# A mixture-of-experts kernel: two kinds of matmul swap places in every second unit, and a one-hot matrix is transposed beside two other transposes

**Trace summary.** One profiled execution on the slowest core, in us unless ns is written; L12 is line 12 of the kernel. 1 busy time (PEld: TensorE's weight loads), 2 busy tenths in 40 slices (PEclk: granted clock), 3 DMA queues, 4 the chain that ended last, 5 costly groups with the idle time before them and its releaser, 6 DMA issues.

```text
span 1351.6 us, 21877 instructions
## 1 busy us (share of the span) xinstructions
PE 1312.9 (97%) x9801; PEld 740.4 (55%) x9801; DVE 341.6 (25%) x676; ACT 325.5 (24%) x699; POOL 0.2 (0%) x4
## 2 busy tenths in 40 slices
PE   6999899999999989999999999999999999999998
PEld 6787899997877633353443354344343344335333
DVE  5666555554676420001010001001001000000100
ACT  5675544444577300010010000001010001000100
POOL 0000000000000000000000000000000000000000
PEclk9999999999999989999999999999999999999999
DMA  9903354365510649999999999999999999999995
GB/s 364 389 37 125 128 186 155 125 231 193 186 64 1 249 155 375 354 362 396 401 409 408 402 409 408 402 409 384 404 403 409 408 402 408 409 401 408 379 403 221
DMA packets 126993, 417.73 MB, mean 309 GB/s; under 512 B 3376, under 2 KB 8112, under 8 KB 126768
## 3 DMA queue, kind: packets, MB, share of 16 engines
q1 hardware_dynamic: 126896, 416.29, 79.9%
HBM read 415.23 MB, written 1.05 MB: 308 GB/s over the span
## 4 chain that ended last, share of the span: by engine, by line
PE 92%; DVE 3%; ACT 3%; issue 1%; DMA 0%; DVEq 0%; SPq 0%; ACTq 0%
PE ps L823 30%; PE ps L805 15%; PE ps L830 10%; PE ps L507 7%; PE ps L508 7%; PE ps L509 7%; PE ps L814 5%; PE ps L849 2%; PE ps L489 1%; PE ps L905 1%; DVE scratch L1376 1%; PE ps L635 1%; ACT scratch L1029 1%; PE ps L772 1%; PE ps L762 1%
## 5 line engine op out<-in xcount | busy, mean ns | idle before, releaser
L823 PE MATMUL ps<-ring,xgT 128*64 128x512 f32 (+1 forms) x1536 | 313.5, 556 | 2.7 <-issue 2.7
L823 PEld LDWEIGHTS ps<-ring,xgT 128*64 128x64 f32 x1536 | 105.8, 138 | 179.4 <-issue 168.8
L1658 DVE TENSOR_TENSOR hT<-ps,hT 128x768 f32<-128x768 f32 (+3 forms) x32 | 24.6, 770 | 625.3 <-PE ps L830 457.5
L805 PE MATMUL ps<-ring,hidT 128*64 128x512 f32 x736 | 167.6, 597 | 0.0
L1484 DVE TENSOR_TENSOR d_lo<-ring,d_hi 128x1024 fp32r<-128x1024 f32 x82 | 100.3, 1224 | 95.0 <-ACT d_hi L1137 94.8
L1178 ACT ACTIVATE hidT<-ps 128x768 f32<-128x768 f32 (+3 forms) x32 | 21.1, 660 | 412.2 <-PE ps L849 412.2
L1137 ACT ACTIVATE d_hi<-ring 128x1024 fp32r<-128x1024 f32 x82 | 87.3, 1064 | 112.4 <-PE ps L509 112.4
L830 PE MATMUL ps<-ring,xgT 128*32 128x256 f32 (+1 forms) x1824 | 102.6, 367 | 0.0
L507 PE MATMUL ps<-hT_hi,d_hi 128*128 128x256 f32 x352 | 99.7, 283 | 1.0 <-DVE hT_lo L1264 1.0
L509 PE MATMUL ps<-hT_hi,d_lo 128*128 128x256 f32 x352 | 99.6, 283 | 0.0
L508 PE MATMUL ps<-hT_lo,d_hi 128*128 128x256 f32 x352 | 99.6, 283 | 0.0
(11 more groups left out here) (256 smaller groups left out, 1405.4 us busy)
## 6 DMA issues: line engine op xcount, KB each, us to landing
ring<-moe_d SPq DMA_DIRECT2D x46, 2048.0 KB, 17.6
ring<-moe_u SPq DMA_DIRECT2D x45, 2048.0 KB, 18.9
ring<-moe_g SPq DMA_DIRECT2D x41, 2048.0 KB, 19.2
more_ring<-moe_g SPq DMA_DIRECT2D x15, 2048.0 KB, 17.2
more_ring<-moe_u SPq DMA_DIRECT2D x11, 2048.0 KB, 17.3
more_ring<-moe_d SPq DMA_DIRECT2D x10, 2048.0 KB, 19.7
ring<-w_in SPq DMA_DIRECT2D x6, 2048.0 KB, 10.7
ring<-dense_g SPq DMA_DIRECT2D x5, 2048.0 KB, 7.7
```

Source lines behind the costliest of these rows:

```text
L805: ins = pe.matmul(ps[q * HALF:(q + 1) * HALF, 4, :], hidT[:, c // 2 % 2, x0:x0 + HALF], w[:, j * D + q * CH:j * D + (q + 1) * CH], start=c ...
L823: ins = pe.matmul(ps[q * HALF:(q + 1) * HALF, b0, 0:wide], xgT[:, k, 0:HALF], w[:, i * cols + q * wide:i * cols + (q + 1) * wide], start=k ...
L1658: nc.vector.tensor_tensor(hid[:, 0:w], ps_flat[:, 2 * CH:2 * CH + w], sig[:, 0:w], ALU.mult).then_inc(dve_done, dve_p.step((g, s, "hid", c)))
```

**Old kernel.**

- time, median of 3 runs: 1354.1 us (1353.79 to 1355.29)
- the profiled execution: 1353.37 us, span 1351.6 us
- granted TensorE clock, mean: 0.993
- TensorE matmul busy: 1312.9 us, 97% of the span
- VectorE, ScalarE busy: 25%, 24%
- HBM read: 415.23 MB, 308 GB/s over the span
- chain that ended last: PE 92%, DVE 3%, ACT 3%, issue 1%, DMA 0%
- halves of g and u, 1024 columns wide (L823): x1536 from `ring`, 313.5 us busy
- halves of d (L805), strips of g and u (L830), strips of d (L814), all from `ring`: 167.6, 102.6, 54.2 us busy

**Computes.**

```python
def swiglu(h, w_gate, w_up, w_down):
    return (jax.nn.silu(h @ w_gate) * (h @ w_up)) @ w_down

def moe_swiglu(h, router_w, w_gate, w_up, w_down):
    xf = h.reshape(N, D)                                  # N = 256, D = 1024
    top_logits, top_idx = lax.top_k((xf @ router_w), 2)
    gates = jax.nn.softmax(top_logits, axis=-1)
    ...                                                   # the rows of each expert are gathered into blocks
    ys = lax.map(expert_block, (xs, blk_e)).reshape(P, D) * slot_gate[:, None]
    return jnp.zeros((N, D)).at[slot_tok].add(ys)         # and scattered back with their gates
```

**Modification.** In big experts the order of the two groups becomes halves, strips in units of even number and strips, halves in those of odd number; units with the 512 columns wide g and u keep halves first. Both groups are rewritten as one function each, for all kinds of unit, with the same matmuls on the same operands. The separate `gates_T` is removed: two of the transposes of `pick_g` go with the transposes of the second slab of hidden activations (after unit 8), and two (where there is a second group of rows) with those of the third (after unit 14), into the upper half of PSUM bank 7. ScalarE copies them out in two parts, one behind each slab's copy. VectorE now overwrites `pick_g` for the next expert after the transposes of the third slab, and the gather waits for the copy of the second part.

```diff
@@ -795,42 +795,46 @@
                                 pe.wait_ge(dve_done, before(g, s, it, "hid", NGU - 1))
                                 pe.wait_ge(dve_done, at((g, s, "add", 3), it))
                     pe.wait_ge(*moe_loaded(g, s, n, it))
-                    if kind == "d":
-                        for j in range(CH // P):
-                            if c < NCH - 1:
-                                x0 = j * P + c % 2 * HALF
+                    cols, ks = (D, CH // P) if kind == "d" else (GU_COLS[c], UNIT // GU_COLS[c])
+                    wide, b0 = cols // HALVES, {"g": 0, "u": 2, "d": 4}[kind]
+
+                    def on_halves():
+                        for i in range(ks):
+                            first, last = i == 0 and (c if kind == "d" else h) == 0, i == ks - 1 and n == U_LAST[kind, c]
+                            if kind == "d":
+                                x0 = (i if c < NCH - 1 else i % 2) * P + (c % 2 if c < NCH - 1 else i // 2) * HALF
+                                x, last = hidT[:, c // 2 % 2, x0:x0 + HALF], last and c == NCH - 1
                             else:
-                                x0 = j % 2 * P + j // 2 * HALF
+                                x = xgT[:, h * ks + i, 0:HALF]
                             for q in range(HALVES):
-                                ins = pe.matmul(ps[q * HALF:(q + 1) * HALF, 4, :], hidT[:, c // 2 % 2, x0:x0 + HALF],
-                                                w[:, j * D + q * CH:j * D + (q + 1) * CH], start=c == 0 and j == 0,
-                                                stop=c == NCH - 1 and j == CH // P - 1, skip_group_check=True)
-                        for j in range(CH // P if nt == BIG else 0):
-                            if c < NCH - 1:
-                                x0 = (4 + j % 2) * P + (c % 2 * 2 + j // 2) * STRIP
+                                ins = pe.matmul(ps[q * HALF:(q + 1) * HALF, b0, 0:wide], x,
+                                                w[:, i * cols + q * wide:i * cols + (q + 1) * wide],
+                                                start=first, stop=last, skip_group_check=True)
+                        return ins
+
+                    def on_strips():
+                        b, c0 = divmod(wide, CH)
+                        for i in range(ks):
+                            first, last = i == 0 and (c if kind == "d" else h) == 0, i == ks - 1 and n == U_LAST[kind, c]
+                            if kind == "d":
+                                x0 = ((4 + i % 2) * P + (c % 2 * 2 + i // 2) * STRIP if c < NCH - 1 else 2 * P + i * STRIP)
+                                x, last = hidT[:, c // 2 % 2, x0:x0 + STRIP], last and c == NCH - 1
                             else:
-                                x0 = 2 * P + j * STRIP
+                                x = xgT[:, h * ks + i, HALF:HALF + STRIP]
                             for q in range(STRIPS):
-                                ins = pe.matmul(ps[q * STRIP:(q + 1) * STRIP, 5, 0:T], hidT[:, c // 2 % 2, x0:x0 + STRIP],
-                                                w[:, j * D + q * T:j * D + (q + 1) * T], start=c == 0 and j == 0,
-                                                stop=c == NCH - 1 and j == CH // P - 1, skip_group_check=True)
+                                ins = pe.matmul(ps[q * STRIP:(q + 1) * STRIP, b0 + b, c0:c0 + wide // 2], x,
+                                                w[:, i * cols + q * wide // 2:i * cols + (q + 1) * wide // 2],
+                                                start=first and c0 == 0, stop=last, skip_group_check=True)
+                        return ins
+
+                    if nt == LITTLE:
+                        ins = on_halves()
+                    elif n % 2 == 0 or cols == CH:
+                        on_halves()
+                        ins = on_strips()
                     else:
-                        cols, ks = GU_COLS[c], UNIT // GU_COLS[c]
-                        wide, b0 = cols // HALVES, 0 if kind == "g" else 2
-                        for i in range(ks):
-                            k = h * ks + i
-                            for q in range(HALVES):
-                                ins = pe.matmul(ps[q * HALF:(q + 1) * HALF, b0, 0:wide], xgT[:, k, 0:HALF],
-                                                w[:, i * cols + q * wide:i * cols + (q + 1) * wide],
-                                                start=k == 0, stop=k == KD - 1, skip_group_check=True)
-                        b, c0 = divmod(wide, CH)
-                        for i in range(ks if nt == BIG else 0):
-                            k = h * ks + i
-                            for q in range(STRIPS):
-                                ins = pe.matmul(ps[q * STRIP:(q + 1) * STRIP, b0 + b, c0:c0 + wide // 2],
-                                                xgT[:, k, HALF:HALF + STRIP],
-                                                w[:, i * cols + q * wide // 2:i * cols + (q + 1) * wide // 2],
-                                                start=k == 0 and c0 == 0, stop=k == KD - 1, skip_group_check=True)
+                        on_strips()
+                        ins = on_halves()
                     ins.then_inc(pe_done, pe_p.step((g, s, "unit", n)))
 
                 def hidden_T(s, it, c):
@@ -841,21 +845,16 @@
                     elif c == 1:
                         pe.wait_ge(act_done, at((g, s, "hidT", 0), it))
                     elif c == 2:
-                        pe.wait_ge(act_done, at((g, s, "pick_gT"), it))
+                        pe.wait_ge(act_done, at((g, s, "pick_gT", 0), it))
                     elif c == 3:
                         pe.wait_ge(act_done, at((g, s, "silu", c), it))
                     for j in range(strips(g, s) * wide // P):
                         b = j // 4 + (6 if c < NGU - 1 else 0)
                         ins = pe.transpose(ps[:, b, j % 4 * P:(j % 4 + 1) * P], hid[:, j * P:(j + 1) * P], ident)
+                    if 1 <= c <= groups(g, s):
+                        for a in range(TT):
+                            ins = pe.transpose(ps[:, 7, T + a * P:T + (a + 1) * P], pick_g[:, a, (c - 1) * P:c * P], ident)
                     ins.then_inc(pe_done, pe_p.step((g, s, "hid_T", c)))
-
-                def gates_T(s, it):
-                    pe.wait_ge(act_done, at((g, s, "hidT", 1), it))
-                    for t in range(groups(g, s)):
-                        for a in range(TT):
-                            j = t * TT + a
-                            ins = pe.transpose(ps[:, 6, j * P:(j + 1) * P], pick_g[:, a, t * P:(t + 1) * P], ident)
-                    ins.then_inc(pe_done, pe_p.step((g, s, "pick_g_T")))
 
                 def expert(s, it=None):
                     pe.wait_ge(act_done, at((g, s, "xgT_a")) if g == 0 else before(g, s, it, "xgT_a"))
@@ -867,10 +866,8 @@
                             scatter(strips_before(g, s)).then_inc(pe_done, pe_p.step((g, s, "scatter")))
                         if n in HID_T_AFTER:
                             hidden_T(s, it, HID_T_AFTER[n])
-                        if n == PICK_T_AFTER:
-                            gates_T(s, it)
                         if n == GATHER_AFTER and (g or s < NE - 1):
-                            pe.wait_ge(act_done, at((g, s, "hidT", 2), it))
+                            pe.wait_ge(act_done, at((g, s, "pick_gT", 1) if groups(g, s) == 2 else (g, s, "hidT", 2), it))
                             gather(s if g else s + 1, it)
                         if n == GATHER_AFTER + 1 and (g or s < NE - 1):
                             gathered_T(s if g else s + 1, it)
@@ -1177,11 +1174,9 @@
                         b0 = 6 * CH if c < NGU - 1 else 0
                         nc.scalar.activation(hidT[:, c % 2, 0:w], ps_flat[:, b0:b0 + w],
                                              ACT.Copy).then_inc(act_done, act_p.step((g, s, "hidT", c)))
-                        if c == 1:
-                            w = groups(g, s) * TT * P
-                            act.wait_ge(pe_done, at((g, s, "pick_g_T"), it))
-                            nc.scalar.activation(pick_gT[:, 0:w], ps_flat[:, 6 * CH:6 * CH + w],
-                                                 ACT.Copy).then_inc(act_done, act_p.step((g, s, "pick_gT")))
+                        if 1 <= c <= groups(g, s):
+                            nc.scalar.activation(pick_gT[:, (c - 1) * T:c * T], ps[:, 7, T:2 * T],
+                                                 ACT.Copy).then_inc(act_done, act_p.step((g, s, "pick_gT", c - 1)))
                     if g or s < NE - 1:
                         rows_out(s if g else s + 1, it)
 
@@ -1658,7 +1653,7 @@
                         nc.vector.tensor_tensor(hid[:, 0:w], ps_flat[:, 2 * CH:2 * CH + w], sig[:, 0:w],
                                                 ALU.mult).then_inc(dve_done, dve_p.step((g, s, "hid", c)))
                         if c == 2 and (g or s < NE - 1):
```

(2 more changed lines are left out.)

**Predicted.** The prediction took the experts as bound by TensorE, with DMA nearly full. About 10 us less work (9 from seams, 1.1 from transposes), minus one or two for waits for weights, gave 1345.5 us, range 1342.5 to 1350.

**Outcome.** About level: a run takes 0.48% less time than it did.

| kernel | median, us | runs | against the runs of before beside it |
|---|---|---|---|
| before | 1353.74 (1353.13 to 1355.29) | 6 | |
| after | 1347.87 (1344.62 to 1349.34) | 6 | 0.9952 [0.9938, 0.9966] |
| after, timed again | 1346.42 (1344.93 to 1347.95) | 4 | 0.9945 [0.9925, 0.9965] |

The kernel before took 1354.01 us (16 runs) beside the second timing. By the medians the change makes the kernel 5.9 and 7.6 us faster. The profiled execution of after took 1346.98 us, its span is 1345.2 us against 1351.6.

The account below looks back on a forecast made before the run.

Parts of the forecast that it names:

- Price of a change of layout: Between units of big experts: 61 seams lose a change of layout of about 0.15 us each, 9 us.
- The one-hot transposes: Separate group of one-hot transposes: its fixed cost of 0.14 us goes away in eight experts, 1.1 us.
- TensorE work in sum: Seams and one-hot transposes together: about 10 us less TensorE work.
- Waits of the gather and the picks: New waits of gather and picks in the experts: they have several units of slack.
- Slack of the last load: End of the weight stream before: last load lands at about 1333.4 us, last unit begins at about 1338.7, 5 us slack.

**Why the prediction was right, and which step was off.**

**What set the outcome.** An expert's weights come in 21 units of 2 MB. TensorE works through a unit of a big expert in "halves" (matmuls on 64 of its columns) and "strips" (on 32), and each step from one kind to the other costs it about 0.15 us. The kernel became faster (1353.74 to 1347.87 us, ratio 0.9952 [0.9938, 0.9966]; 1354.01 to 1346.42 in a second timing) because TensorE now makes that change of layout only inside the units of big experts and no longer between most of them as well. The strips of two units in a row take 3.59 us, where apart they took 3.74. The new order alone shortened a big expert by 1.63 us and the kernel to 1348.91 us, against 1354.01 before; with strips first in nearly every unit, so that like groups don't meet, a unit took 5.45 us as before and the kernel 1353.44, against 1354.00. TensorE's work fell by 10.6 us in all, but the profiled execution became only 6.4 us shorter, as the last loads of weights landed too late for more.

**Price of a change of layout: right.** The prediction gave 0.15 us to each of 61 seams between units. Measured: 0.14 to 0.15 us at a seam. The Trainium skill, TensorEngine Tiling (Array Packing), Key Properties, says that changing the tiling mode, and not merely the tile, drains TensorE; by that rule like beside like is free of it, and the traces agree: 7.02 us for two units' halves together against 7.16 apart.

**The one-hot transposes: right in kind, small in size.** They were to give 1.1 us by their fixed cost, 0.14 in each expert. Moved alone they shortened big experts by 0.15 to 0.17 us and little ones by 0.3, in sum 1.7 us of TensorE work; the timed kernel, 1352.71 us against 1354.01, can't be told from no gain. What was left out is the seam that the separate group broke in a little expert, where all units are halves: there four units and the group held TensorE 14.31 us before (642.49 to 656.80), and the four units alone 13.79 with the group gone (642.43 to 656.22). Of these 0.52 us the two transposes take back 0.22 at their new place.

**TensorE work in sum: right.** About 10 us were forecast. A big expert is 1.90 to 1.93 us shorter, a little one 0.30, the first expert 2.1 from its second unit to the first scatter (118.98 to 116.91 us), in sum 10.6.

**Waits of the gather and the picks: right.** They were said to have units of slack, and TensorE's list of waits shows none on them within the experts.

**Slack of the last load: the term that was mis-sized.** The prediction let the last load of the kernel before land at 1333.4 us, by bytes over the full rate of 409 GB/s, 5 us ahead of its use; it let the loads gain about 4 us more, and allowed 1 to 2 us of waits. That load landed at 1335.7 us (issued at 1314.2, 21.4 us to landing) and its unit began at about 1338.7: the slack was 3.0 us. In the changed kernel it landed at 1332.1, 3.6 us earlier, and the last unit began at 1332.25 us. These 3.0 and 3.6 us are what the stream of weights allowed, and the profiled execution became 6.4 us shorter (span 1351.6 to 1345.2). TensorE waited 2.9 us for weights, and the last expert took 3.4 us longer than unhindered (4.0 in a second profile). So the loads gained nearly what was forecast, but the landing isn't where the full rate puts it: by the same reckoning over the changed kernel's 1320 to 1336 us (16 us at 212 GB/s are 8.3 at 409) the load would have been there at 1328.3, 3.8 us before it was. The DMA engines' share and rate in 40 slices of 1300 to 1340 us, the changed kernel first and the kernel before below it:

```profile
DMA  9987899999999999999999999655444100000000
GB/s 397 399 340 264 326 399 397 401 387 332 385 385 401 408 408 399 418 414 397 418 426 385 410 406 406 274 217 209 205 205 184 57 0 16 0 0 16 0 0 0
```

```profile
DMA  9999999999999999999999999999999983200000
GB/s 426 401 401 410 422 410 383 389 391 393 383 381 389 391 391 381 381 408 418 393 410 406 418 393 410 430 393 406 414 422 397 393 340 156 82 8 0 0 16 0
```

The changed kernel's stream drops to half its rate at about 1325 us, with a share of 4 to 6 tenths, and goes on so for some 6 us; before, it fell to nothing in 2 to 3. Half of the 16 DMA engines had finished while the rest still carried the last loads. The trace's times of the 16 increments of the last load's semaphore show it: in the changed kernel eight came from 1325.6 to 1326.9 us and eight from 1330.2 to 1332.1; before, all 16 came from 1332.8 to 1335.7. The Trainium skill, DMA: Bandwidth & Descriptors, on why a DMA increments its semaphore by 16, says that the engines of one DMA finish independently and the semaphore counts them all; by that rule the slowest engine sets the landing, and the wait until 1332.25 us agrees. With the last expert's two 512-column units loaded only by half, these waits were gone, that expert took 76.01 us and the kernel 1342.69, against 1346.42 for the whole change timed beside it. The same edit did nothing to the kernel before (1353.74 us against 1354.00, ratio 1.0001).

**Time.** 1345.5 us was forecast and 1347.87 measured, a gain of 8.6 us against 5.9 by the medians and 6.4 in the profiled executions. The last expert lost 3.4 us to late weights (4.0 in the second profile) where 1 to 2 had been allowed for, and the work saved was 0.6 us more than the 10 forecast. In the profiled execution TensorE also came 0.8 us later to the second unit of the first expert, in code that isn't touched: at 491.57 us before and 492.35 (490.48 + 1.87) after. The granted clock in 460 to 470 and 470 to 480 us was 0.93 and 0.90 before, 0.70 and 0.62 after, and in 480 to 490 us 0.66 before, 1.00 after. During the first unit's halves it was 0.54 before, near the lower of its two levels (1.2 GHz), and 1.00 after, the higher (2.4 GHz); they took 6.59 and 3.65 us. The second profile of the changed kernel lost only 0.2 us there, but waited longer at the end: its last load landed at 1332.1 us too, and its span was the same 1345.2 us. So in these two the landing of the last load set the end, not the work of TensorE.

**What to carry to other kernels.**

Where TensorE works with column tiles of different widths, put groups of the same width beside each other across the borders of units: here 0.15 us for each change of layout, 10.6 us of TensorE work with what the transposes gave, and nothing but the order of work was touched. Price both streams before such a change: the kernel was bound by TensorE with 3 us of room in the stream of weights, and 3.4 us of the 10.6 went to waits for it. Count that room to the landing of the slowest DMA engine (issue and time to landing of the last load), not by bytes over the full rate, and look for the stretches where loads wait for slots, since only there did a faster TensorE pull them ahead.

**What the runs showed that I had not expected.**

- At the end of a stream that had been full for some 650 us with hardly a pause, about half of the rate (180 to 250 GB/s) ran on for 5 to 6 us. The kernels whose stream had no pauses in 1240 to 1280 us, behind the last pair of big experts, show it (both profiles of the whole change, the new order alone, the shorter last loads). It did not appear in the four whose loads paused there for slots (the kernel before, with and without shorter last loads, the transposes moved alone, strips first), down to 205 to 229 GB/s in single slices of 1 us.
- The pauses seem to let the slower engines catch up, though no run changed the pauses alone. The time from the first to the last of a load's 16 increments was 0.5 us at 614 us in the changed kernel, grew to 8.8 us at 1265 and was 6.5 at the last load. In the kernel before it fell twice, from 6.0 us at 924 to 1.6 at 944 and from 5.3 at 1256 to 1.3 at 1277, and was 2.9 at the last load. Why some engines fall behind others in a full stream stays open. The table at the end has every kernel of the study at its last load.
- The length of an expert that doesn't wait for weights repeats to 0.01 us from one execution to the next while whole runs of one kernel differ by 3 to 5 us. In the profiled executions much of the difference lies ahead of the experts: the first scatter stood at 609.26 us in one profile of the changed kernel, at 608.71 in another and, with only later loads altered, at 606.80, that one at a mean granted clock of 0.996. So where a change acts on the experts, their lengths are the sharper measure.

| kernel | last load lands at, us | first to last increment, us | last increment after the mean, us |
|---|---|---|---|
| before | 1335.7 | 2.9 | 1.7 |
| before, last loads shorter | 1329.4 | 2.7 | 1.7 |
| one-hot transposes moved alone | 1334.4 | 2.3 | 1.3 |
| strips first nearly everywhere | 1338.2 | 3.8 | 2.4 |
| after | 1332.1 | 6.5 | 3.4 |
| after, profiled again | 1332.1 | 6.6 | 3.6 |
| new order alone | 1335.7 | 8.3 | 5.1 |
| after, last loads shorter | 1324.9 | 6.8 | 3.7 |
